# Gated linear attention: level products in column tiles, head norms by tiled products with ones

**Trace summary.** How to read it: one execution, slowest core, us unless ns; L and a number is a source line. 1 busy time by engine, 2 the same in 40 slices (tenths; PEclk the granted TensorE clock), 3 DMA queues, 4 the chain that set the end, 5 groups by cost and what they waited for, 6 DMA issues and landing times.

```text
span 1577.8 us, 32293 instructions
## 1 busy us (share of the span) xinstructions
PE 1536.0 (97%) x12484; PEld 1496.4 (95%) x12484; DVE 1051.6 (67%) x1638; ACT 805.0 (51%) x1298; POOL 107.0 (7%) x137
## 2 busy tenths in 40 slices
PE   7999999999999999999999799999999999999998
PEld 6999999999998899999989589999999999999998
DVE  5578756666566567785569757665567786576654
ACT  5566545444444456564455555444465754454442
POOL 1000011000220000000210010000200001200000
PEclk9999999999999999999999799999999999999999
DMA  5444455555555347886598625555554445555552
GB/s 194 161 161 137 161 187 182 181 174 176 183 177 182 120 148 257 294 288 199 186 322 302 232 88 187 177 175 180 185 189 161 136 161 174 173 187 186 180 173 101
DMA packets 268085, 292.66 MB, mean 185 GB/s; under 512 B 6068, under 2 KB 260404, under 8 KB 267982
## 3 DMA queue, kind: packets, MB, share of 16 engines
q1 hardware_dynamic: 264860, 283.32, 54.0%
q0 software_dynamic: 2544, 7.83, 1.4%
q10 hardware_dynamic: 578, 0.08, 0.0%
HBM read 282.99 MB, written 8.22 MB: 185 GB/s over the span
## 4 chain that ended last, share of the span: by engine, by line
PE 88%; DVE 5%; ACT 4%; DMA 2%; issue 2%; SPq 0%; DVEq 0%; ACTq 0%
PE banks L504 26%; PE banks L506 26%; PE banks L508 26%; ACT whi L470 2%; DVE wlo L478 1%; PE banks L971 1%; DMA raw<-in_w_in_c 1%; PE banks L1455 1%; PE banks L962 1%; DMA raw<-in_w_out_c 1%; PE banks L2239 0%; DVE prod L2131 0%; PE banks L2276 0%; PE banks L525 0%; PE banks L2218 0%
## 5 line engine op out<-in xcount | busy, mean ns | idle before, releaser
L470 ACT ACTIVATE whi<-raw 128x1024 fp32r<-128x1024 f32 (+1 forms) x480 | 500.7, 1044 | 615.9 <-PE banks L508 522.7
L478 DVE TENSOR_TENSOR wlo<-raw,whi 128x1024 fp32r<-128x1024 f32 (+1 forms) x480 | 581.5, 1213 | 330.9 <-ACT whi L470 330.4
L504 PE MATMUL banks<-xh,whi 128*128 128x264 f32 x2560 | 741.2, 290 | 1.6 <-DVE xl L626 0.8
L506 PE MATMUL banks<-xl,whi 128*128 128x264 f32 x2560 | 727.4, 284 | 0.0
L508 PE MATMUL banks<-xh,wlo 128*128 128x264 f32 x2560 | 726.7, 284 | 0.0
L504 PEld LDWEIGHTS banks<-xh,whi 128*128 128x128 f32 x2560 | 484.3, 189 | 5.4 <-issue 2.3
L506 PEld LDWEIGHTS banks<-xl,whi 128*128 128x128 f32 x2560 | 484.7, 189 | 0.7 <-issue 0.5
L508 PEld LDWEIGHTS banks<-xh,wlo 128*128 128x128 f32 x2560 | 482.0, 188 | 0.0
L504 PE MATMUL banks<-acth,whi 128*128 128x264 f32 x1216 | 345.6, 284 | 1.5 <-DVE actl L1713 1.5
L506 PE MATMUL banks<-actl,whi 128*128 128x264 f32 x1216 | 344.7, 284 | 0.0
L508 PE MATMUL banks<-acth,wlo 128*128 128x264 f32 x1216 | 344.3, 283 | 0.0
(11 more groups left out here) (328 smaller groups left out, 1048.2 us busy)
## 6 DMA issues: line engine op xcount, KB each, us to landing
raw<-in_w_up SPq DMA_DIRECT2D x88, 1024.0 KB, 4.9
raw<-in_w_in_a SPq DMA_DIRECT2D x48, 1024.0 KB, 5.0
raw<-in_w_down SPq DMA_DIRECT2D x32, 1024.0 KB, 5.0
raw<-in_w_out_a SPq DMA_DIRECT2D x24, 1024.0 KB, 5.0
raw<-in_w_down SPq DMA_DIRECT2D x16, 768.0 KB, 4.3
raw<-in_w_in_b SPq DMA_DIRECT2D x12, 1024.0 KB, 5.0
raw<-in_w_in_c SPq DMA_DIRECT2D x12, 1024.0 KB, 6.3
states<-in_state_gla SPq DMA_DIRECT2D x8, 512.0 KB, 6.0
```

Source lines behind the costliest of these rows:

```text
L470: act.activation(whi[:, slot, 0:k, side], raw[:, slot, 0:k, side], ACT.Copy)\
L478: dve.tensor_tensor(wlo[:, slot, 0:k, side], raw[:, slot, 0:k, side], whi[:, slot, 0:k, side].bitcast(F32), ALU.subtract)\
L504: pe.matmul(bank[:, 0:TOK], whi[:, slot, c, side], rh[:, c0 + c, :], start=(c0 + c == 0), stop=False)
L506: pe.matmul(bank[:, 0:TOK], whi[:, slot, c, side], rl[:, c0 + c, :], start=False, stop=False)
```

**Starting point.**

| what | value |
|---|---|
| time, median of 3 | 1582.11 us (1580.05 to 1584.3) |
| profiled execution, time of its own | 1579.61 us |
| its span | 1577.8 us |
| PE busy, matmuls | 1536.0 us (97%), 12484 |
| PEld busy, weight loads | 1496.4 us (95%) |
| DVE busy | 1051.6 us (67%) |
| ACT busy | 805.0 us (51%) |
| POOL busy | 107.0 us (7%) |
| chain that ended last, by engine | PE 88%, DVE 5%, ACT 4%, DMA 2%, issue 2% |
| mean granted TensorE clock | 0.993 |

**Reference program.**

```python
def gla_recurrence(q, k, v, log_a, s0):
    ...
        cum = jnp.cumsum(ac, axis=1)
        o_inter = jnp.einsum('bthk,bhkv->bthv', qc * jnp.exp(cum), S)
        decay = jnp.exp(jnp.where(causal, cum[:, :, None] - cum[:, None, :], -jnp.inf))
        att = jnp.einsum('bthk,bshk,btshk->bhts', qc, kc, decay)
        o_intra = jnp.einsum('bhts,bshv->bthv', att, vc)
    ...

def gla_mixer(h, s0, w_in, w_gate, b_gate, gn, w_out):
    ...
    o = o * lax.rsqrt(jnp.mean(o * o, axis=-1, keepdims=True) + EPS) * gn.astype(jnp.float32)
    o = o.reshape(bsz, L, dv).astype(h.dtype) * jax.nn.silu(g)
    return o @ w_out, s_fin.astype(s0.dtype)
```

**Change tried.** The products of levels 0 to 6 are split into column tiles: for each 32, 64 or 128 keys only the queries of the same block are multiplied, and the results land in the same rows and columns of the bank. The rest of the bank keeps what was there; the mask skips it as before. The sums of squares use a block of ones of 32 columns per head, each head in a column tile of its own, so that each sum stands on 32 rows. The root and the inverse run on 128 rows in place of 4, and each head's inverse is spread from row 32h by a one-row product with ones. The two selecting matrices and what made them go.

```diff
+STRIPE = 32
...
-        sel_t = over("sel_t", "actl", 0, [GH, GH, P])
-        hstd = over("hstd", "actl", 2048, [GH, TOK])
-        hinv = over("hinv", "actl", 3104, [GH, TOK])
+        hstd = over("hstd", "actl", 2048, [P, TOK])
+        hinv = over("hinv", "actl", 3104, [P, TOK])
         o_tok = over("o_tok", "actl", 4224, [P, DV])
-        sel_h = over("sel_h", "actl", 5248, [P, GH, GH])
...
                 if i == 2 * DC + 3:
                     w(pe, "hinv")
                     for h in HEADS:
-                        gla_t.did(pe.matmul(HEAD_INV[h][:, 0:TOK], sel_t[:, h, :], hinv[:, :], start=True,
-                                            stop=True), f"bc{h}")
+                        row = slice(32 * h, 32 * h + 1)
+                        gla_t.did(pe.matmul(HEAD_INV[h][:, 0:TOK], ones[row, 0:P], hinv[row, :], start=True,
+                                            stop=True, tile_position=(32 * h, 0)), f"bc{h}")
...
                 for h in HEADS:
                     for b in range(NBLK):
-                        at, side = (h * NBLK + b) * P // 2, slice(b * P, (b + 1) * P)
-                        right = rr[:, h, side].rearrange("p (n e m) -> p n e m", e=2, m=m)[:, :, 1, :]
-                        mm = pe.matmul(SCORES[:, at:at + P // 2].rearrange("p (n m) -> p n m", m=m),
-                                       lk[:, h, side], right, start=True, stop=True, skip_group_check=True)
+                        at = (h * NBLK + b) * P // 2
+                        for k0 in range(0, P, max(2 * m, STRIPE)):
+                            keys, width = max(m, STRIPE), max(2 * m, STRIPE)
+                            right = rr[:, h, b * P + k0:b * P + k0 + width]\
+                                .rearrange("p (n e m) -> p n e m", e=2, m=m)[:, :, 1, :]
+                            mm = pe.matmul(SCORES[k0:k0 + keys, at + k0 // 2:at + (k0 + width) // 2]
+                                           .rearrange("p (n m) -> p n m", m=m),
+                                           lk[:, h, b * P + k0:b * P + k0 + keys], right, start=True, stop=True,
+                                           skip_group_check=True, tile_position=(0, k0))
...
             gla_s.wait(pe, "osq")
-            gla_g.wait(pe, "sel")
-            for c in range(DC):
-                mm = pe.matmul(HEAD_SUMS[0:GH, 0:TOK], sel_h[:, c // 2, :], o_sq[:, c, :], start=(c == 0),
-                               stop=(c == DC - 1))
+            for e in range(2):
+                for h in HEADS:
+                    own_rows = slice(32 * h, 32 * h + 32)
+                    mm = pe.matmul(HEAD_SUMS[own_rows, 0:TOK], ones[:, 0:32], o_sq[:, 2 * h + e, :],
+                                   start=(e == 0), stop=(e == 1), skip_group_check=True,
+                                   tile_position=(0, 32 * h))
...
-                    did(act.activation(sel_t[:, :, :], ident[0:GH, 0:GH].unsqueeze(2)
-                                       .broadcast_to([GH, GH, P]), ACT.Copy), "selt")
...
-                    did(act.activation(hstd[:, :], HEAD_SUMS[0:GH, 0:TOK], ACT.Sqrt, scale=1.0 / DV,
-                                       bias=eps[0:GH, :]), "hstd")
+                    did(act.activation(hstd[:, :], HEAD_SUMS[:, 0:TOK], ACT.Sqrt, scale=1.0 / DV,
+                                       bias=eps[:, :]), "hstd")
...
-            gla_g.did(pool.memset(sel_h[:, :, :], 0.0), "zero_sel")
-            gla_g.wait(pool, "zero_sel")
-            for h in HEADS:
-                mm = pool.memset(sel_h[:, h, h:h + 1], 1.0)
-            gla_g.did(mm, "sel")
```

More of the change, by code:

```diff
@@ L1343, in build @@
                    + ["a0", "a1", "a2", "a3", "a4"] + [f"sn{b}_{h}" for b in SAMPLES for h in HEADS])
-        S_NAMES = (["rank", "selt", "gain", "absz", "e", "ln", "a", "ea", "lk", "ks"]
+        S_NAMES = (["rank", "gain", "absz", "e", "ln", "a", "ea", "lk", "ks"]
                    + [f"tv{c}" for c in range(DC)] + ["vf", "otok", "vrow"]
@@ L1348, in build @@
                    + [f"sm{b}_{h}" for b in SAMPLES for h in HEADS])
-        G_NAMES = ["zero_att", "zero_no", "zero_qz", "zero_sel", "sel"]
+        G_NAMES = ["zero_att", "zero_no", "zero_qz"]
         T_NAMES = (["gl"] + [f"z{h}" for h in HEADS] + ["dg"]
```

**Estimate beforehand.** TensorE was taken to bound the kernel here; savings of 2.8 + 2.5 + 1.3 + 0.7 = 7.3 us, less 0.8 that may come back, left 6.5 us: 1575.6 us predicted, range 1569 to 1582.

**After the run.** New time over old: 0.9946, so faster.

With both parts of the change the kernel took 1573.9 us (median of 7 runs, 1569.61 to 1580.83) against 1582.78 us before (7 runs): ratio 0.9946, 95% interval 0.993 to 0.9963, which is 8.5 us faster (5.9 to 11.1). A second timing beside other kernels gave 1571.64 us against 1581.57 us, ratio 0.9934 (0.992 to 0.9947).

A forecast was written before the change was run, and what follows sets the result against it.

The forecast's parts named there:

- TensorE bounds this stretch, so time off its queue comes off the end almost whole.: Through gated linear attention and behind the head norms TensorE was called the bound; nearly all time saved there should shorten the kernel.
- A small pass costs 24 ns; the levels save 2.8 us.: Level products, levels 0 to 6: small column-tiled passes at 24 ns give 9.3 us in place of 12.1, saving 2.8 us.
- Head sums 2.5 us, inverse products 1.3 us.: Head norms: tiled sums go from 3.65 to 1.1 us, inverse products from 1.97 to 0.7 us, saving 2.5 and 1.3 us.
- the 0.8 us that the prediction let come back: VectorE's work per level and the wait behind the head sums may take back 0.8 us of the 7.3 us saved.
- The clock behind the head norms, 0.7 us.: Behind the narrow head-norm products the lowered granted clock recovers in half of the cases: 0.7 us expected.
- Small passes at 60 ns would make the kernel slower, 1587 us: Level products: loads and matmuls of one column tile take turns, 368 passes take 22 us, 10 us more; slower given 0.10.

**Why the prediction held, and where its terms were off.**

The main cause: the products of levels 0 to 4 go around four column tiles that load and multiply at the same time, and TensorE, which was busy without a gap there, needs 5.5 us for levels 0 to 6 in place of 13.2 us. With only this part the kernel was 5.5 us faster (ratio 0.9965). With the same tiles taken one after the other, eight matmuls at a time, the 320 passes of levels 0 to 4 took 9.5 us in place of 3.7, no less than these levels took before (9.4 us, five sevenths of 13.2). The second part, the head norms, gave 4.6 us alone (ratio 0.9971). The prediction was 1575.6 us; 1573.9 us was measured.

*TensorE bounds this stretch, so time off its queue comes off the end almost whole.* Right in the main, too sure in "whole". Of 11.5 us taken off TensorE in the profile of the change (7.7 for the levels, 2.6 for the sums, 1.2 for the inverse products) 2.1 us came back as a wait for a sample's state and 0.7 us as one for the reciprocal. That leaves 8.7 us; the runs gave 8.5 and, in a second timing, 10.4 us. The first wait was not foreseen. The load of state 5 is issued behind a weight piece, once VectorE has freed a weight buffer, in both kernels less than 0.1 us before the products of level 4. Before, the state was needed 7.5 us after its issue (508.65 to 516.12 us); the two states issued there landed after 5.9 and 6.6 us, so 0.9 us or more were to spare. With shorter levels the need came 5.1 us after the issue (504.90 to about 510.0 us in the second profile of the change), and the load took 7.2 us to land. The earlier need is the larger part; why the load also landed at least 0.6 us later stays open. With that state alone loaded one weight piece earlier 0.4 us of waiting was left, at another state; with states 5 to 7 loaded earlier the wait was gone altogether.

*A small pass costs 24 ns; the levels save 2.8 us.* This is the term that was mis-sized: passes start 9 ns apart (62 in 0.53 us), and the levels saved 7.7 us on TensorE. The estimate took a quarter of the 108 ns of a pass before, 27 ns, and only 3 ns off that for tiles that overlap. But 27 ns is what a narrow pass took with no change of tile, eight matmuls in a row in the same one; going around four tiles is a factor of three on top. The profile before had the hint, and the prediction named it without using its size: the sample outputs, in four tiles, ran 8 passes in 0.57 us, 71 ns each, where passes of that width took 231 ns each alone. The Trainium skill, in "TensorEngine Tiling (Array Packing)", Key Properties, says that different tiles can load weights and multiply in parallel; the trace agrees, with 9 ns against 27 ns. The same page of the Trainium skill, under Instruction Overhead, says that each matmul has an overhead of about 60 cycles, so that one of a single column has the same latency as one of 60. Sixty cycles at 2.4 GHz are 25 ns, an estimate from that page's figure; it is near the 27 ns between starts in one tile and does not fit the 9 ns across four, where the measurement decides.

*Head sums 2.5 us, inverse products 1.3 us.* Both right: 3.65 to 1.10 us and 1.97 to 0.73 us. The 0.7 us that TensorE then waits for the reciprocal fits the 0.8 us that the prediction let come back, for VectorE's work per level and a wait behind the head sums.

*The clock behind the head norms, 0.7 us.* The prediction gave 0.7 us for a dip of the granted clock behind the old head norms that would vanish in half of the cases. Not shown. The kernel with the old head norms and the new levels ran that stretch at a granted clock of 1.00, so the dip does not follow the old products every time. Of two profiles with the old norms one has it, of six with the new ones none; no run isolates what it is worth.

*Small passes at 60 ns would make the kernel slower, 1587 us* (10 us more for the levels, less what the head norms and the clock give). That did not happen: even in one column tile a pass took 27 ns.

That the sum came out so near is in part luck, because errors stood against each other: the levels saved 4 to 5 us more than was reckoned, 2.1 us of it was lost to a wait that no term named, and the 0.7 us for the clock is not shown.

**What to carry to other kernels.**

Where a product needs 32 columns of weights or fewer, put neighbouring instructions in different column tiles: the order of the loop was worth a factor of 2.6 here (9.5 against 3.7 us) for the same instructions, and without it the split of levels 0 to 4 gained nothing. When a bounding engine gets faster, look at every transfer that landed with little to spare before, and compare the time from its issue to its use with the time it takes to land: here 7.5 us against at most 6.6 us became 5.1 us against 7.2 us. A chain of helper steps between two products, here a table load of 1.28 us, a root of 0.48 us and a reciprocal of 1.80 us, becomes the next wait when the work that covered it shrinks.

**What the runs showed of the hardware.**

The times of one kernel's runs go with the granted clock. Over 29 runs of the kernel before, each with its mean clock, the time fell by the fitted line 1.3 us for each 0.001 of mean granted clock (correlation -0.90), from 1588.1 us at 0.989 to 1576.84 us at 0.996. Where the clock falls is not fixed by the program: with TensorE having waited 2.3 us for the first level's factors, the change ran on at 0.50 in one profile (488 to 490 us) and at 1.00 in the next one of the same program. The clock was lowered around there in four of the six profiles with split levels and in neither of the two without, but it fell before the first product of a level. What decides it stays open.

Pairs of an fp32 weight load of 32 columns and a matmul pass of 16 columns started every 9 ns when four column tiles took turns, at the full clock of 2.4 GHz, and every 27 ns with eight matmuls in a row in one tile. Eight matmuls of 264 columns (16 passes) summed into four column tiles took 1.10 us; the same number of passes of 4 weight columns without column tiles had taken 3.65 us. VectorE's reciprocal of 264 columns took 1.79 us on 4 partitions and 1.80 us on 128.
